# Chunk loop of a hybrid SSD and delta-rule block: order of the diagonal products, of the loads and of the output gating

### Which function is being tuned?

```python
# SSD branch, per chunk
lmat   = exp(where(causal, a_cum_l - a_cum_s, -inf))
y_diag = einsum('bclgn,bcsgn->bcgls', cc, bc) * lmat @ xc      # diagonal product
y_off  = cc @ prev * exp(a_cum)                               # product with the state
y_ssm  = rms_norm_groups((y_diag + y_off + d_skip * x) * silu(z)) * norm_g
# delta-rule branch, per chunk
v_new  = u - w @ state
o      = q_dec @ state + qk @ v_new
state  = state * last + k_dec^T @ v_new
y_gdn  = rms_norm(o) * norm_g * silu(gate)
```

### Which lines change?

The second diagonal product is issued right after the first (VectorE adds it right after the first, too), the `dec` load comes second in SyncE's list instead of sixth, the load of the gate tile `gt` moves from SyncE's to ScalarE's queue, and VectorE computes `ygdn` before `mix_scores` instead of behind it.

```diff
         def loads(c, more):
             load_qk(c, 1)
+            load_dec(c, 1)
             load_bv(c, 1)
             load_xbc(c, 1)
             load_kd(c, 1)
             load_mq(c, 1)
-            load_dec(c, 1)
             load_z(c, 1)
-            load_g(c, 1)
             if more:
                 load_inv(c, 2)
...
             diag(c, 0)
+            after(pe, y_sum, c * 3 + 2)
+            diag(c, 1)
             after(pe, in_kd, c * 16 + 16)
             after(pe, y_sum, c * 3 + 1)
...
                 by_head(PA, batch, lambda h: mq[:, h, :], lambda h: vnew[:, h, :], o_done)
-            after(pe, y_sum, c * 3 + 2)
-            diag(c, 1)
             after(pe, xcd_ready, c + 1)
...
             act.dma_start(y_c[:, KD:2 * KD, tokens(c)], ygdn[:, :, :]).then_inc(yg_kept, 16)
+            if more:
+                act.dma_start(gt[:, :, :], spill_c[:, J_GATE:J_GATE + GATE_T, tokens(c, 1)]).then_inc(in_g, 16)
...
             add_diag(c, 0)
+            add_diag(c, 1)
...
-            add_diag(c, 1)
             after(dve, st_done, c + 1)
...
-            if more:
-                mix_scores(c, 1)
             after(dve, ot_done, c + 1)
             after(dve, in_g, c * 16 + 16)
             after(dve, yg_kept, c * 16)
             v.scalar_tensor_tensor(out=ygdn[:, :, :], in0=bank(PC, 2).rearrange("p (h d) -> p h d", h=8), scalar=pcol("gdn_norm_g"),
                                    in1=gt[:, :, :], op0=ALU.mult, op1=ALU.mult).then_inc(yg_out, 1)
+            if more:
+                mix_scores(c, 1)
```

### Where does the old version spend its time?

How to read it: one execution, slowest core, us unless ns; L and a number is a source line. 1 busy time by engine, 2 the same in 40 slices (tenths; PEclk the granted TensorE clock), 3 DMA queues, 4 the chain that set the end, 5 groups by cost and what they waited for, 6 DMA issues and landing times. The chain is left out here.

```text
span 3015.0 us, 30250 instructions
## 1 busy us (share of the span) xinstructions
PE 2647.5 (88%) x11984; PEld 2133.1 (71%) x11984; DVE 1406.7 (47%) x1093; ACT 530.4 (18%) x530; POOL 1045.1 (35%) x549
## 2 busy tenths in 40 slices
PE   4999998877799867666789969999999999999995
PEld 3788886655578656555567747888888888888774
DVE  0679775222134055555223366444444444444664
ACT  3100102344320012222111231000000000000332
POOL 1223332434333242442223634333333333333361
PEclk8999999989899979788899989999999999999998
DMA  5222222556632456554343231111111111111231
GB/s 172 70 85 88 106 91 84 172 193 194 205 141 99 120 152 163 159 127 107 126 140 139 88 108 56 56 42 56 42 45 52 42 56 42 56 42 62 73 103 69
DMA packets 275593, 303.21 MB, mean 101 GB/s; under 512 B 43646, under 2 KB 241611, under 8 KB 271435
## 3 DMA queue, kind: packets, MB, share of 16 engines
q1 hardware_dynamic: 231120, 219.86, 24.6%
q10 hardware_dynamic: 44410, 82.50, 7.2%
HBM read 215.82 MB, written 86.51 MB: 100 GB/s over the span
## 5 line engine op out<-in xcount | busy, mean ns | idle before, releaser
L407 PE MATMUL ps<-act_hi,w_hi 128*128 128x512 f32 x2320 | 928.7, 400 | 40.5 <-DVE act_lo L1744 17.2
L411 PE MATMUL ps<-act_hi,w_lo 128*128 128x512 f32 x2320 | 915.4, 395 | 0.0
L410 PE MATMUL ps<-act_lo,w_hi 128*128 128x512 f32 x2320 | 910.8, 393 | 0.0
L392 POOL TENSOR_SCALAR w_hi<-w_raw 128x1024 fp32r<-128x1024 f32 x219 | 244.9, 1118 | 1543.9 <-PE ps L407 772.5
L394 POOL TENSOR_TENSOR w_lo<-w_raw,w_hi 128x1024 fp32r<-128x1024 f32 x219 | 581.1, 2654 | 18.3
L407 PEld LDWEIGHTS ps<-act_hi,w_hi 128*128 128x128 f32 x2320 | 437.8, 189 | 146.9 <-issue 28.0
L411 PEld LDWEIGHTS ps<-act_hi,w_lo 128*128 128x128 f32 x2320 | 437.6, 189 | 105.1
L410 PEld LDWEIGHTS ps<-act_lo,w_hi 128*128 128x128 f32 x2320 | 437.8, 189 | 101.8 <-issue 2.2
L1417 PE MATMUL ps<-f_hi,w_hi 128*128 128x512 f32 x480 | 189.1, 394 | 0.0
L2183 DVE SCALAR_TENSOR_TENSOR ring_a<-xin,par,ring_a 128x1024 f32<-128x1024 f32 x108 | 183.0, 1694 | 12.5 <-DVE ring_a L2183 1.6
L1421 PE MATMUL ps<-f_hi,w_lo 128*128 128x512 f32 x480 | 188.2, 392 | 0.0
(11 more groups left out here) (266 smaller groups left out, 3020.5 us busy)
## 6 DMA issues: line engine op xcount, KB each, us to landing
w_raw<-in_w_in_dram SPq DMA_DIRECT2D x34, 1024.0 KB, 5.3
spill<-ring_b ACTq DMA_DIRECT2D x68, 512.0 KB, 2.6
w_raw<-in_w_ffn_gate_dram SPq DMA_DIRECT2D x17, 1024.0 KB, 5.4
w_raw<-in_w_ffn_up_dram SPq DMA_DIRECT2D x17, 1024.0 KB, 5.4
w_raw<-in_w_ffn_down_dram SPq DMA_DIRECT2D x16, 1024.0 KB, 5.0
qkv_a<-spill SPq DMA_DIRECT2D x8, 1536.0 KB, 6.8
dec_a<-cum_rows SPq DMA_DIRECT2D x16, 512.0 KB, 13.9
gdn_in<-hrow ACTq DMA_DIRECT2D x8, 1024.0 KB, 13.3
```

The lines of the kernel that those rows point to most:

```text
L392: nc.gpsimd.tensor_scalar(hi, raw, 1.0, 0.0, ALU.mult, ALU.add).then_inc(split_done, 1)
L407: first = nc.tensor.matmul(o, wh, mov[0][:, k, c], start=(k == 0), stop=False)
L410: nc.tensor.matmul(o, wh, mov[1][:, k, c], start=False, stop=False)
L411: last = nc.tensor.matmul(o, wl, mov[0][:, k, c], start=False, stop=(k == KD - 1))
```

### What were the times without the change?

| what | value |
|---|---|
| time, median of 3 | 3012.04 us (3009.53 to 3032.07) |
| profiled execution | 3017.27 us, span 3015.0 us |
| TensorE, VectorE, GpSimd, ScalarE busy in the span | 88%, 47%, 35%, 18% |
| one turn of the chunk loop (start of the decay subtraction at 1202.07 to the next at 1248.32) | 46.25 us |
| TensorE waiting for `ygdn` (L984) ahead of the state product (L761), seven times | 104.5 us |
| GpSimd subtraction and mask of `dec`, ScalarE exponential | 3.61, 4.49 and 1.91 us |
| VectorE: four operations on `rhs`, two on `qs` (L935), one addition of a diagonal product (L919) | 2.7, 1.28, 0.69 us |
| TensorE: one diagonal product of eight heads (L742) | 1.95 us |
| VectorE: `ygdn` (L984) | 1.27 us |

### Did it help?

Run time went up by 0.77%.

The changed kernel takes 3037.52 us (median of 15 runs, 3033.23 to 3040.91) against 3012.04 us before: a ratio of 1.0077 with a 95% interval of 1.0063 to 1.0091. It is slower, by 25 us between the medians. Its profiled execution has a span of 3037.9 us.

What follows compares the result with a forecast made beforehand. The 46 us chunk turn was taken as bound by the loop through `dec`; the new turn, 27 + 12 + 2 + 1.3 + 4.8, about 47 us, was read as no change: 3012 us, range 2980 to 3034 us.

Steps and rivals of the forecast that it cites:

- the wait for `xbc` would give back what the loop through `dec` gained: Chunk loop: waiting for `xbc` behind `dec` cancels the 5 us a chunk gained; turn about 47 us, no change, 3012 us.
- the loop through `dec`: Chain taken to bound the 46 us turn: 13.95 us until the `dec` load's issue, 17.0 load, 15 more through `mix_scores`.
- the next `dec` load would be issued 9 us after `mix_scores`: From the end of `mix_scores` to the `dec` load: about 9 us instead of 13.95, 5 us a chunk gained.
- The sum: From `mix_scores` to the `dec` load: `rhs` 2.7, `qs` 1.3, two diagonal products of 1.95, addition 0.7: about 9 us.
- `dec` would take 14 us without the loads ahead of it: `dec` load in SyncE's queue: 14 us instead of 17.0 once the loads formerly ahead no longer precede it.
- `bv` and `xbc` add 4.5 us: Loads behind `dec` in one queue: they add about 4.5 us, so `xbc` lands about 27 us after `mix_scores`.
- the rest of the turn takes 20.1 us: From the landing of `xbc` to the end of `mix_scores`: 12 + 2 + 1.3 + 4.8 us.
- The terms as put: New chunk-loop turn: 27 (from 9 + 14 + 4.5) + 12 + 2 + 1.3 + 4.8, about 47 us.
- The case named as the slower one: `dec` still takes 17 us or more, `xbc` lands 4 us later, seven turns add 28 us: 3040 us.

### Why was the prediction wrong?

The main cause of the slowdown is that the `dec` load (8 KB of decays broadcast to 128 partitions, 1 MB) was put ahead of the `bv` and `xbc` loads in SyncE's queue. The next chunk's `xbc` then lands behind a broadcast that takes 16.1 us, and TensorE stands 12.6 us a turn (88.5 us in seven) in front of its transpose. The runs show it from both sides: with the load moved back behind `xbc` and all else as changed, the kernel took 0.9938 of the time before instead of 1.0077; with that one move made in the old kernel, 1.0063; with half the broadcast in the changed kernel, 0.9926.

- **That the wait for `xbc` would give back what the loop through `dec` gained** was the right mechanism, and TensorE's wait for the gated output `ygdn` (104.5 us before) did vanish. On each SDMA engine descriptors are consumed in ring order, says the Trainium skill ("DMA: Bandwidth & Descriptors", Queues, rings and completion order); the trace agrees, as `xbc` was released 4.6 us after `dec` (1210.71 against 1206.07) though it has its own data and semaphore.
- **That the next `dec` load would be issued 9 us after `mix_scores`** (VectorE's product of `dec` with the scores) is the first step that failed: over the seven turns it was 11.1 to 12.3 us, 11.4 on average. The sum used durations of another moment and left one out. In the longest turn (12.3 us, 1177.14 to 1189.45), VectorE's four operations on `rhs` took 3.8 us, not 2.7: the last one took 1.67 us, not 0.69, as GpSimd's scaling of the state (1178.08 to 1180.42) now falls on it. Then TensorE's product with the second half of `rhs`, 2.08 us and not in the sum, stands in its list ahead of the diagonal products; `qs`, 1.3 us in the sum, was done during it. The first diagonal product took 3.62 us at a granted clock of 0.50 (about 2.5 us or more in every turn), not the 1.95 us of a full clock, after TensorE had stood twice, for 1.70 and 1.15 us, waiting for `rhs`. The kernel before had run the state product there at 0.53, and its clock was back at 1.00 in the window of the diagonal product.
- **That `dec` would take 14 us without the loads ahead of it** is the second: it took 16.1 us in the changed kernel, 17.0 before, 16.5 behind `xbc` and 16.4 in the old kernel with the move alone. The prediction gives no row for the 3 us that it takes off, and the loads ahead were worth about 1 us. The broadcast is slow with nothing ahead of it, as this stretch of the changed kernel shows (the last two columns are the DMA engines' busy share and GB/s):

```profile
1190.00:1200.00 10.00, 7.37 (x55) 6.17 (x54) 7.71 (x9) 2.25 (x3) 0.00 (x0) 1.00 0.33 72
```

The stretch begins just behind the issue of `dec`, after almost five microseconds in which nothing moved. At 72 GB/s the 1.05 MB of `dec` take 14.6 us, an estimate, and its start comes on top. With half the broadcast the load took 10.1 us.

- **That `bv` and `xbc` add 4.5 us** held (3.7 to 4.6 from the release of `dec` to that of `xbc`). **That the rest of the turn takes 20.1 us** (12 from the transpose of `xbc` to the end of the SSD branch's scaling, L978 and now L979, 2 for the lower clock, 1.3 for `ygdn`, 4.8 for `mix_scores`) was too much: it was 17.9 on average. In the longest turn the first two came to 13.2 us, and `mix_scores` took 3.2, with GpSimd idle for the first 0.6 us of it (until 1225.64).

So the first two misses add 2.4 and 2.1 us a turn, the second of them from the issue of `dec` to the transpose of `xbc` (20.6 us on average against 18.5), and the rest of the turn takes 2.2 back. The terms as put add up to 47.6 us, which was rounded to 47, and the average was 49.8. Of the 23.7 us that the loop lost, the 2.2 us in seven turns are 15; the other 8 lie between 47.6 and the 46.4 us of the kernel before: the sum itself was a small loss, and was rounded to none. The case named as the slower one, `dec` at 17 us or more and `xbc` 4 us later for 3040 us, gave nearly the right time, but partly by luck: `dec` took 16.1 us, and about as much was lost ahead of its issue as in the load. The range ended at 3034 us, although a load measured at 17.0 us was the plain reading.

What the other three parts are worth by themselves was not tried. Together with the `dec` load behind `xbc`, in fourth place, they gain 0.6%, and the turn falls to 43.9 us; with it in second place they gain nothing that can be seen (1.0077 with them, 1.0063 without).

### What carries over to other kernels?

A load that is moved up in a queue pushes back every load it passes, by its own service and by what its issue waits for: ask for each of those when its reader comes, with the full measured time of the load in front. Try a slow broadcast behind the loads that are needed first, even if its own chain is the longest; here that place of one line is worth 1.4%. When a chain is rebuilt, take each duration at the clock and with the neighbour that the operation will have in the new order.

### What did the runs show of the hardware?

The broadcast of 8 KB of DRAM rows to 128 partitions (1 MB) took 16.1 to 17.0 us, while 1 MB without a broadcast (`qk`) took 5.3 us in the kernel before. In the 10 us after its issue in the changed kernel, with nothing ahead of it, 72 GB/s moved and the DMA engines were busy for 0.33 of the time.

VectorE and GpSimd slowed each other where both had operations with two inputs in SBUF. From the timeline of the changed kernel:

```profile
1177.85 0.81 DVE L931 TENSOR_TENSOR rhs<-bv,rhs 128x512 f32<-128x512 f32 x1
1178.08 2.34 POOL L688 TENSOR_TENSOR s_ssm<-s_ssm,tmh 128x1024 f32<-128x1024 f32 x1
1178.58 0.68 DVE L928 TENSOR_TENSOR rhs<-ps,tmh 128x512 f32<-128x512 f32 x1
...
1179.29 1.67 DVE L931 TENSOR_TENSOR rhs<-bv,rhs 128x512 f32<-128x512 f32 x1
```

L928 has one input in PSUM and takes 0.68 us beside GpSimd's operation; L931 has both in SBUF, and its second one takes 1.67 us, not the 0.69 us of the kernel before. It ends 0.54 us after that operation does (1180.96 against 1180.42), which itself took 2.34 us, not 1.90. The Trainium skill ("SBUF — State Buffer", Who interferes with whom) says that a VectorE instruction with two SBUF inputs contends with a GpSimd instruction that reads SBUF; these rows agree. `mix_scores`, two operations of that kind, took 2.35 us with GpSimd idle for most of it (the old kernel with the `dec` load moved alone) and 4.8 us with GpSimd busy (the kernel before).
